# Expert gathers of four slots by 32 tokens, with the v sums on four column tiles of TensorE

## The diff under test

A slot now holds four picks of 32 tokens, so a diagonal is 128 x 32, and the slots s, s+1, s+2, s+3 of a group write four blocks of 32 rows of `acc`. PE moves gates and picks to this layout with matmuls (`spread`) in place of DVE copies. The normalised rows are loaded four times per tile into a buffer of four blocks. PE runs its sums ahead of the stages named in `LATE` and of the values part of a head. ACT copies the blocks of scores that need no mask, and the turned rows ahead of the query. x1 is kept in x's buffer, whose next load waits for its store. The costs of the plan are set anew; its segments keep their groups.

```diff
-HB = P // 2
+BLOCKS = 4
+HB = P // BLOCKS
...
+LATE = ("kv_rows", "ffn_turn", "spread")
+def ahead_of_sums(stages):
+    n = 0
+    while n < len(stages) and stages[n][1] not in LATE:
+        n += 1
+        if stages[n - 1][1] in ("head", "pages"):
+            break
+    return n
...
 def block_of(s):
-    return s % 2
+    return s % BLOCKS
...
             def v_group(it, g):
                 if g == 0:
                     after(pe, on.acc_free, it)
-                for r in range(0, G, 2):
-                    for s in (g * G + r, g * G + r + 1):
-                        pe.wait_ge(on.diag_made, it * SLOTS + s + 1)
-                        pe.wait_ge(v_loaded[s % RING], (it * (SLOTS // RING) + s // RING + 1) * 16)
-                    for half in range(2):
-                        for s in (g * G + r, g * G + r + 1):
-                            rows = slice(block_of(s) * HB, block_of(s) * HB + HB)
-                            last = nc.tensor.matmul(acc[rows, half, :], diag[:, s % RING, :],
-                                                    v_ring[:, s % RING, half * 512:half * 512 + 512],
-                                                    start=(s < 2), stop=(s >= SLOTS - 2))
+                slots = range(g * G, (g + 1) * G)
+                for s in slots:
+                    pe.wait_ge(on.diag_made, it * SLOTS + s + 1)
+                    pe.wait_ge(v_loaded[s % RING], (it * (SLOTS // RING) + s // RING + 1) * 16)
+                for half in range(2):
+                    for s in slots:
+                        rows = slice(block_of(s) * HB, block_of(s) * HB + HB)
+                        last = nc.tensor.matmul(acc[rows, half, :], diag[:, s % RING, :],
+                                                v_ring[:, s % RING, half * 512:half * 512 + 512],
+                                                start=(s < BLOCKS), stop=(s >= SLOTS - BLOCKS))
...
             def spread(u, part, i):
+                h0, h1 = parts_of(u)[part]
+                first, n = head_place(u, i, h0) * TOPK, (h1 - h0) * TOPK
+                pe.wait_ge(on.picked, selected(u, part, i))
+                for t, src in enumerate((gate_next, pick_next)):
+                    for b in range(BLOCKS):
+                        for k in range(BLOCKS):
+                            c0 = t * 256 + b * (n // BLOCKS)
+                            last = nc.tensor.matmul(F[2][k * HB:(k + 1) * HB, c0:c0 + n // BLOCKS], ident[:, b * HB:(b + 1) * HB],
+                                                    src[:, first + k:first + n:BLOCKS], start=True, stop=True)
+                last.then_inc(on.spread_made, 1)
...
             def tile(it):
                 for g, stages in enumerate(PLAN[it]):
-                    ahead = 1 if has_pages(stages) else len(stages)
-                    for s in stages[:ahead]:
+                    ahead = ahead_of_sums(stages)
+                    split = ahead and stages[ahead - 1][1] == "head"
+                    for s in stages[:ahead - 1 if split else ahead]:
                         stage(*s)
+                    if split:
+                        stage(*stages[ahead - 1], half=0)
                     v_group(it, g)
+                    if split:
+                        stage(*stages[ahead - 1], half=1)
                     for s in stages[ahead:]:
                         stage(*s)
...
             def load_xn2(it):
-                for i in range(2):
-                    act.dma_start(xn2_cur[i * HB:(i + 1) * HB, :, :], a["scratch"][columns(it)].rearrange("(j p) d -> p j d", j=2))\
+                for k in range(BLOCKS):
+                    act.dma_start(xn2_cur[k * HB:(k + 1) * HB, :, :], a["scratch"][columns(it)].rearrange("(b t) d -> t b d", b=BLOCKS))\
                         .then_inc(on.xn2_loaded, 16)
...
                     if h < H:
+                        if f:
+                            act.wait_ge(on.scores_masked, f * H + h + 1)
+                            for half in range(2):
+                                w = min(4, max(0, f - 4 * half)) * P
+                                if w:
+                                    last = nc.scalar.copy(W[0][:, half * 512:half * 512 + w], F[half][:, 0:w])
+                            last.then_inc(on.scores_kept, 1)
                         act.wait_ge(on.max_made, f * H + h + 1)
```

More of the change, by code:

```diff
@@ L142, in pick_stages @@
         stages += [("query", h + 1)] + [("tops", h)] * (n - 1)
-    return stages + [("select", (part, i)) for i in range(n)]
+    for i in range(n):
+        stages += [("select", (part, i))] + ([("spread", (part, i))] if u != SAMPLE else [])
+    return stages
 def front_of(u):
@@ L153, in rest_of @@
     return sum([pick_stages(u, part) for part in range(1, len(parts_of(u)))], [])
-COST = {"norm": 5, "turn": 3, "z_in": 5, "z_gate": 6, "latent": 5, "latent_norm": 8, "conv": 7, "kv_rows": 2, "q_proj": 6, "q_latent": 4,
-        "head": 10, "attn": 3, "mix_norm": 10, "mix_out": 4, "ffn_norm": 7, "ffn_turn": 3, "query": 8, "tops": 6.5, "select": 10, "pages": 8,
-        "sample_picks": 3}
+COST = {"norm": 4.5, "turn": 3, "z_in": 3, "z_gate": 4, "latent": 4, "latent_norm": 7, "conv": 4, "kv_rows": 2, "q_proj": 4, "q_latent": 4,
+        "head": 7, "attn": 3, "mix_norm": 9, "mix_out": 3, "ffn_norm": 6, "ffn_turn": 2.5, "query": 7.5, "tops": 6.5, "select": 9, "spread": 2, "pages": 7,
+        "sample_picks": 2}
 START_SLOTS, START_PIECES = 6, N_IN + N_OUT + 3
@@ L267, in build @@
         rot = sb("rot", [ROPE, ROPE])
-        low_keys = sb("low_keys", [P, 512])
+        low_keys = sb("low_keys", [P, P])
         q_limit = sb("q_limit", [P, TILES])
@@ L293, in build @@
         wgt = sb("wgt", [P, SLOTS])
-        xn2_cur = sb("xn2_cur", [P, 2, D])
-        rows_next = sb("rows_next", [P, 2, D])
+        xn2_cur = sb("xn2_cur", [P, BLOCKS, D])
+        rows_next = sb("rows_next", [P, D])
         mo = sb("mo", [P, 2, D])
@@ L306, in build @@
         y_t = sb("y_t", [P, D])
-        y_squares = sb("y_squares", [P, 512])
+        y_squares = sb("y_squares", [P, 256])
         kv_rows_t = sb("kv_rows_t", [P, KV + ROPE])
         small = sb("small", [P, 96])
-        sv = sb("sv", [P, PH, 2, TOPK])
+        sv = sb("sv", [P, 2, TOPK])
         si_u = sb("si_u", [P, PH, 2, TOPK], U32)
-        si = sb("si", [P, PH, 2, TOPK])
+        si = sb("si", [P, 4, 2, TOPK])
         s_new = sb("s_new", [SB, H * SB])
@@ L345, in page_rows @@
             return prompt_keys[n // TILES][:, n % TILES, :]
[L347 to L352 removed]
+        pages_T = [x_t[:, 0:512], x_t[:, 512:1024], rows_next[0:ROPE, 0:512]]
+        SPREAD = [W[0], W[1], W[2], W[3], W[4], mix_raw, o_lat, xn2_next]
+        flat_z = z_ext[:, :, :].rearrange("p c t -> p (c t)")
+        score_rows = flat_z[0:3 * SB * H, KV:KV + 512]
         COLS_SCORES, COLS_SUMS, COLS_VALUES = 256, 256, 384
[L355 removed]
+        value_rows = flat_z[:, 0:KV]
         stage_uk, stage_sub = u_ring[:, 0, :], u_ring[:, 1, 0:2 * KEYS]
         stage_vec, stage_state = u_ring[0:VEC_ROWS, 2, 0:P], u_ring[0:2 * SB, 3, 0:CW]
[L362 to L364 removed]
+        q_lat = rows_next[:, :].rearrange("p (c h t) -> p c h t", c=2, h=H)
+        q_lat_s = rows_next[:, 512:512 + 2 * H * SB].rearrange("p (c h t) -> p c h t", c=2, h=H)
         q_ro_flat = q_ro[:, :, :].rearrange("p h t -> p (h t)")
@@ L374, in build @@
          C_L, C_RL) = range(16)
-        C_SS3B = 36
+        C_SS3 = 56
         C_PM, C_GM, C_PL, C_PLS, C_LIM = 16, 20, 24, 28, 32
@@ L435, in load_x @@
                 if what == "norm" and i == 0:
-                    after(sp, on.x1_kept, f)
+                    after(sp, on.x1_stored, f * 16)
+                    after(sp, on.xn2_made, f)
                 elif what == "norm":
@@ L441, in load_x @@
                 else:
-                    sp.wait_ge(on.x1_kept, f)
+                    sp.wait_ge(on.x1_stored, f * 16)
+                    sp.wait_ge(on.xn2_made, f)
                 src = a["x_prompt"][0, f * P:(f + 1) * P, :] if u != SAMPLE else a["x_sample"].rearrange("b s d -> (b s) d")
@@ L533, in _ @@
                 load_w(SAMPLE, k)
-            load_x("rest", TILES)
             sp.wait_ge(on.qlat_kept, TILES + 1)
@@ L547, in _ @@
                     load_page(b, n, [(page_rows(b, n), "cache_ckv"), (pages_kr[b % 2][:, n, :], "cache_krope")])
+            sp.wait_ge(on.olat_kept, TILES * H + SB)
+            load_x("rest", TILES)
             for k in range(N_IN + WR, PIECES):
@@ L551, in _ @@
             sp.wait_ge(on.picked, len(SELECTS))
-            sp.wait_ge(on.xn2_stored, TILES * 16)
+            sp.wait_ge(on.xn2_stored, (TILES + 1) * 16)
             for t in range(SB):
@@ L691, in head_start @@
                     pe.wait_ge(on.scores_masked, n)
+                    if f:
+                        pe.wait_ge(on.scores_kept, n - H)
                 for half in range(2):
@@ new lines, in v_group @@
+                for s in slots:
[7 more added lines that the diff above has]
```

(94 more changed lines are left out.)

46 lines of the change are left out of this document (20 added, 26 removed).

## The program it belongs to

```python
def peer_block(x, w_query, sub_keys, expert_u, expert_v):
    q = (x @ w_query).reshape(t, PEER_HEADS, 2, PEER_DK // 2)
    s = jnp.einsum('thcd,ckd->thck', q, sub_keys)
    sv, si = lax.top_k(s, PEER_TOPK)
    ...
    top_s, pos = lax.top_k(cand, PEER_TOPK)
    experts = jnp.take_along_axis(cidx, pos, axis=-1)
    g = jax.nn.softmax(top_s, axis=-1)
    u = expert_u[experts]
    v = expert_v[experts]
    a = jax.nn.gelu(jnp.einsum('td,thkd->thk', x, u))
    return jnp.einsum('thk,thkd->td', g * a, v)
```

## Where the time went without the edit

| | before |
|---|---|
| time, median of 3 | 3635.55 us (3634.86 to 3635.61) |
| profiled execution: time, span | 3647.04 us, 3645.2 us |
| granted TensorE clock, mean | 0.827 |
| busy PE / DVE / ACT / POOL | 69% / 62% / 22% / 64% |
| moved by DMA | 1278.40 MB, 351 GB/s over the span |
| of it indirect gathers | 1082.26 MB, 78.2% of 16 engines' span |

### One profiled run, no edit

How to read it: one execution, slowest core, us unless ns; L and a number is a source line. 1 busy time by engine, 2 the same in 40 slices (tenths; PEclk the granted TensorE clock), 3 DMA queues, 4 the chain that set the end, 5 groups by cost and what they waited for, 6 DMA issues and landing times.

```text
span 3645.2 us, 38663 instructions
## 1 busy us (share of the span) xinstructions
PE 2532.4 (69%) x11488; PEld 1408.1 (39%) x11488; DVE 2275.6 (62%) x5446; ACT 797.5 (22%) x2035; POOL 2317.6 (64%) x2068
## 2 busy tenths in 40 slices
PE   7457765778763778877565888866667778776764
PEld 6335443545431434434222544533334333332321
DVE  2484576555688456657887466568863555554774
ACT  1111312132111213331112233221111222221111
POOL 0164654566555577777676666666776777767774
PEclk9778877989876889988787999978777888888777
DMA  5398997988987999999999998999999999999998
GB/s 228 112 345 333 386 345 262 366 304 287 367 304 246 336 410 371 360 390 411 399 379 345 396 382 301 345 386 372 388 355 387 359 396 395 394 370 397 411 390 320
DMA packets 368615, 1278.40 MB, mean 351 GB/s; under 512 B 59308, under 2 KB 77910, under 8 KB 353048
## 3 DMA queue, kind: packets, MB, share of 16 engines
q0 software_dynamic: 297216, 1082.26, 78.2%
q1 hardware_dynamic: 62324, 168.67, 12.2%
q10 hardware_dynamic: 8868, 25.00, 2.1%
HBM read 1262.31 MB, written 13.48 MB: 350 GB/s over the span
## 4 chain that ended last, share of the span: by engine, by line
DVE 37%; PE 27%; DMA 16%; issue 8%; ACT 6%; POOL 3%; SPq 2%; DVEq 0%; ACTq 0%; POOLq 0%
DVE u_ring L1563 14%; PE acc L873 8%; DMA u_ring<-in_expert_u,pick_cur 7%; PE front L572 6%; DMA v_ring<-in_expert_v,pick_cur 3%; PE front L751 3%; DVE si_u L1440 3%; DVE sv L1439 2%; DVE work L1440 2%; POOL u_ring L1680 2%; DVE work L1439 2%; PE front L698 2%; ACT diag L1125 2%; DMA w_ring<-in_w_pieces 2%; POOL v_ring L1680 1%
## 5 line engine op out<-in xcount | busy, mean ns | idle before, releaser
L873 PE MATMUL acc<-v_ring,diag 128*64 128x512 f32 x4096 | 1180.0, 726 | 671.5 <-ACT diag L1125 489.6
L1680 POOL DMA_INDIRECT v_ring<-in_expert_v,pick_cur x1024 | 1164.4, 1137 | 684.7 <-PE acc L873 421.2
L1680 POOL DMA_INDIRECT u_ring<-in_expert_u,pick_cur x1024 | 1137.5, 1111 | 609.0 <-issue 294.6
L1563 DVE CUSTOM_DVE_ANT_0 u_ring<-u_ring,xn_cur 128x1024 f32<-128x1024 f32 x1024 | 1212.7, 1222 | 419.6 <-DMA u_ring<-in_expert_u,pick_cur 394.1
L873 PEld LDWEIGHTS acc<-v_ring,diag 128*64 128x64 f32 x4096 | 350.4, 166 | 1376.4 <-issue 713.0
L1118 ACT ACTIVATE gelu<-dots 128x4 f32<-128x4 f32 x256 | 52.7, 206 | 1855.6 <-DVE dots L1563 1855.0
L572 PE MATMUL front<-work,w_ring 128*128 128x256 f32 (+4 forms) x1520 | 309.3, 346 | 31.7 <-DMA w_ring<-in_w_pieces 15.1
L1125 ACT ACTIVATE diag<-ident,wgt 128x64 f32<-128x64 f32 x1024 | 269.2, 334 | 172.1 <-DVE wgt L1569 159.9
L572 PE MATMUL front<-mo,w_ring 128*128 128x256 f32 (+4 forms) x1520 | 298.6, 338 | 0.0
L572 PEld LDWEIGHTS front<-work,w_ring 128*128 128x128 f32 (+1 forms) x1520 | 252.6, 204 | 86.5 <-issue 36.1
L572 PEld LDWEIGHTS front<-mo,w_ring 128*128 128x128 f32 (+1 forms) x1520 | 253.7, 202 | 22.8
(11 more groups left out here) (257 smaller groups left out, 2327.4 us busy)
## 6 DMA issues: line engine op xcount, KB each, us to landing
w_ring<-in_w_pieces SPq DMA_DIRECT2D x110, 1024.0 KB, 8.2
u_ring<-in_expert_u,pick_cur POOLq DMA_INDIRECT x1024, 9.3
v_ring<-in_expert_v,pick_cur POOLq DMA_INDIRECT x1024, 8.4
v_ring<-in_w_pieces SPq DMA_DIRECT2D x10, 1024.0 KB, 11.2
x_t<-in_x_prompt SPq DMA_DIRECT2D x16, 512.0 KB
work<-in_cache_ckv SPq DMA_DIRECT2D x64, 128.0 KB, 16.1
xn_cur<-scratch ACTq DMA_DIRECT2D x14, 512.0 KB, 10.1
w_ring<-in_w_pieces SPq DMA_DIRECT2D x6, 768.0 KB, 8.3
```

The lines of the kernel that those rows point to most:

```text
L873: last = nc.tensor.matmul(acc[rows, half, :], diag[:, s % RING, :], v_ring[:, s % RING, half * 512:half * 512 + 512], start=(s < 2), stop= ...
L1563: v.tensor_tensor_reduce(u_ring[:, slot, :], u_ring[:, slot, :], xn2_cur[:, block_of(r), :], 1.0, 0.0, ALU.mult, ALU.add, dots[:, g * G + ...
L1680: pool.indirect_dma_start(ring[:, slot, :], None, a[table][0], bass.IndirectOffsetOnAxis(ap=pick, axis=0)).then_inc(loaded[slot], 16)
```

## Expected

The prediction took transfer rate, PE's in-order queue and DVE's dot products to bound the kernel in turn. From 3635 us it took 125 us saved and added 24 us of traffic: 3534 us, predicted as 3535 us, range 3440 to 3615.

## Timing with the edit

Slower: a run takes 2.7% more time than it did.

The changed kernel takes 3733.28 us (median of 8 runs, 3724.13 to 3740.21), the kernel before 3635.2 us in the same comparison (median of 8). The ratio is 1.0271, 95% interval 1.0256 to 1.0285: 98 us slower. The forecast was 3535 us.

The account below looks back on a forecast made before the run.

Parts of the forecast that it names:

- putting the sums ahead of late stage parts: In PE's queue: together with copies moved from DVE to ACT, said to shorten the same loop a little more; no separate size.
- Four column tiles: PE's v sums: four tiles side by side take an estimated 1.9 us per group of four slots instead of 3.65 us.
- 450 us forecast: PE's v sums: total PE time saved, from about 1.75 us less in each of 256 groups.
- half of the share of the sums in the chain (146 us): PE's v sums on the critical path: half of their 292 us, 8% of the span, some 146 us.
- 125 us come back: Whole kernel: time expected back from the change before new traffic, 90 us plus 35 us.
- 90 us where transfers leave room: Stretches where transfers do not fill the engines: 90 us expected back.
- 35 us elsewhere: The rest of the kernel, including stretches with transfer engines full, where a quicker PE only waits: 35 us expected back.
- the forecast's own case for a slower kernel: Transfers bound nearly everywhere, 24 us paid fully, four-slot waits and lower clock 20 us more: 3680 us; slower given 0.14.
- 24 us for 18 more loads: Normalised rows: 32 transfers of 512 KB instead of 14, some 9 MB more, 24 us at 385 GB/s if nothing hides it.

## Looking back

### Why the prediction was wrong

**The main cause: PE's new order.** The forecast said that putting the sums ahead of late stage parts would shorten the loop a little more. It lengthened it. With the order of before put back alone the kernel took 3651.51 us in place of 3733.28 us, so the order costs 82 us of the 98 by which the changed kernel is slower. PE takes its queue in order, and a group's sums are what it waits for longest (1097.3 us of idle time ahead of them in the changed kernel): they need the diagonals, which come after DVE's four dots of the next group, ACT's gelu and its diagonals, and the v rows. Whatever stands behind the sums waits with them, and the engines that need it wait too (ACT idled 5.83 us for the turned rows of one group). In the 57 groups with stage parts behind the sums PE idles 344 us ahead of the sums, summed over the trace; with the old order the same groups have 78 us. The forecast priced nothing for the stage parts that now stand behind the sums. Which of these parts (keys, turned rows, picks, values of a head, and what follows them in the group) costs most was not tested. The Trainium skill says in "PSUM — Partial Sum Buffer", Engine vs sequencer instructions, that matmuls start and complete in program order; the trace agrees: in one group the turn of the rows, whose input was ready at about 469.0 us, began at 478.50 us, behind sums that began at 474.92 us.

**The halved sums: the saving of PE was right, its worth was not.** Most of the rest of the miss is here: with the order put back alone the kernel is still 116 us above the forecast 3535 us. Four column tiles take 1.92 us a group at full clock against 3.65 us, as estimated, and 418 us of PE's time went, against 450 us forecast. The step that failed is the next one, that half of the share of the sums in the chain (146 us) would leave the path, and 125 us come back: 90 us where transfers leave room, 35 us elsewhere. With the order of before alone, groups 0 to 64, at a DMA share of 0.87, took 1028 us in place of 1043, and the rest of the kernel, at 0.96 to 1.00, took 2438 us in place of 2419. PE was busy for 368 us less than in the kernel before, and idle for that much more: the wait for v rows rose from 181.8 to 551.2 us, while that for diagonals fell from 489.6 to 312.4 us. In the chain PE's share fell from 27% to 23%, and that of DMA rose from 16% to 23%. So the saving became waiting, as the forecast's own case for a slower kernel had it (transfers as the bound nearly everywhere), though other waits may have a part in it, as told below; the 125 us were far too much.

In the new order the sums are worth more. Running every sum twice, which gives PE 463 us of busy time back, cost 90 us. With the whole layout undone (two tiles, pairs of slots, two loads of the rows) the kernel took 3751.94 us, 19 us more, although 8.4 MB are spared; as 7.3 MB less were worth 36 us, that puts the change from two tiles to four, without its traffic, at some 60 us (an estimate).

**The traffic was put too small.** The forecast had 24 us for 18 more loads, from bytes and rate. With 14 of the 32 loads of rows left out, the kernel took 3697.72 us: 7.3 MB cost 36 us, where 385 GB/s makes 19 us. The transfer engines gave back 27 us of their time, and DVE's wait for the rows at a tile's start fell from 16.2 to 0.9 us. But the kernel before, with two loads per tile, waited 17.6 us there, so the change didn't add that wait; what makes up the rest of the 36 us is open.

**The clock fell as the forecast's case for a slower kernel feared, and was not the main cause.** The mean granted clock went from 0.827 to 0.741, and in 147 of 256 groups the sums took over 3.3 us, wholly or mostly at the 1.2 GHz level (one group took 3.64 us at a granted clock of 0.50, after PE had idled 12.30 us; another 1.92 us at 1.00). In the kernel before, too, 149 of 256 groups took over 3.7 us, where full clock gives 3.65 us (waits between their pairs of slots included). Yet with the old order alone the clock was 0.747 and the kernel 82 us faster, and with the sums doubled it was 0.821 and the kernel 90 us slower. So the clock explains neither the 82 us nor which of these kernels is faster; what the lower clock costs by itself no run shows, for the doubled sums bring more work with the higher clock.

**Sums that wait for four slots may cost, which no run shows alone.** The forecast's case for a slower kernel had named these waits beside the clock. The kernel with doubled sums on four tiles has the same PE work in the sums as the one with the whole layout undone (1224.2 and 1214.3 us) and is 72 us slower. At the 36 us measured for 7.3 MB, the 8.4 MB of rows between the two make some 40 us of that; the other 30 us or so (an estimate) are left for the waits and for the matmuls of `spread`.

**The plan's new costs did no harm.** With the costs of before put back alone the kernel took 3767.88 us, 35 us more.

**What stays open.** With the old order alone the kernel is still 0.51% (0.35 to 0.68%) slower than before. The 36 us of the rows would bring it to about 3616 us if the two add up (an estimate; not run together), a gain of some 20 us over the kernel before. How much of the rest of the forecast's 125 us went into waits for transfers, into sums that wait for four slots and into the lower clock was not taken apart: two tiles or doubled sums were not run with the old order. The shared buffer of x and x1 was not undone; DVE waits 31.1 us for the loads of x in the changed kernel (20.4 us and 10.7 us) against 12.0 us before, but whether that reaches the end was not tested. Nor were ACT's copies and PE's spread of the picks tested alone.

### What to carry to other kernels

In an in-order queue, put the work that waits for the slowest chain last, not first: stage parts that are ready should not stand behind sums whose operands come from two other engines and a transfer. A line's share of the chain is no price for shortening it: where the transfers are busy all the time (a DMA share of 1.00 here), 81 us less of PE's work gave no time back. When an engine's work is halved but it waits on others, doubling it again tells what it is worth, here 90 us for 463 us of busy time. A reload beside a full stream of transfers can cost more than its bytes: 36 us here, where bytes and rate make 19 us.

### What the runs showed of the hardware

Four float32 column tiles of 32 run side by side like two of 64: 16 matmuls of 512 columns took 1.92 us and 3.65 us, at the same step of 0.43 us. PE's granted clock went down as its work did, from 0.827 to 0.741 in mean, and came back to 0.821 when the sums were run twice. A higher clock did not go with a shorter time: of two runs at 0.821 and 0.747 the one with the lower clock was 172 us faster (3823.54 and 3651.51 us; they differ in the sums and in the order, so this is no price of the clock).
